# Hybrid decoder layer on 8 cores: last token tile in one transfer, softplus grouped, sample sums later, one up unit moved

**Profile.** One profiled execution on the slowest core, in us unless ns is written; L12 is line 12 of the kernel. 1 busy time (PEld: TensorE's weight loads), 2 busy tenths in 40 slices (PEclk: granted clock), 3 DMA queues, 4 the chain that ended last, 5 costly groups with the idle time before them and its releaser, 6 DMA issues.

```text
span 2030.9 us, 41865 instructions; the slowest of 8 cores (2009.9 to 2030.9 us)
## 1 busy us (share of the span) xinstructions
PE 1833.3 (90%) x14420; PEld 1240.5 (61%) x14420; DVE 997.2 (49%) x1949; ACT 661.3 (33%) x1426; POOL 570.8 (28%) x664
## 2 busy tenths in 40 slices
PE   4769888998887998869988999999999999999996
PEld 3546566675555676646655666666666666666554
DVE  4857677766776574662426142332414233231345
ACT  3535566664554544345433100101010100101031
POOL 5531565654446655332000020201111020100011
PEclk9889999999999998889999999999999999999887
DMA  9575334233333345342767656555655646454537
GB/s 223 179 146 97 61 75 87 56 67 69 79 76 80 60 96 132 67 84 54 169 132 162 104 94 115 86 123 79 124 88 100 109 84 115 76 103 73 95 51 140
DMA packets 152730, 203.55 MB, mean 100 GB/s; under 512 B 49840, under 2 KB 137136, under 8 KB 137520
## 3 DMA queue, kind: packets, MB, share of 16 engines
q0 software_dynamic: 19952, 112.79, 34.6%
q1 hardware_dynamic: 125664, 83.87, 15.6%
q10 hardware_dynamic: 6912, 4.20, 0.7%
HBM read 270.37 MB, written 38.27 MB: 152 GB/s over the span
## 4 chain that ended last, share of the span: by engine, by line
PE 74%; DVE 7%; DMA 6%; issue 5%; ACT 4%; POOL 2%; DVEq 0%; ACTq 0%; SPq 0%; another core or an unknown queue 0%; POOLq 0%
PE pb L1215 48%; PE pb L1071 14%; DMA arena<-xp 2%; DVE arena L1357 2%; PE pb L1175 2%; DMA arena<-xm 2%; PE pb L1173 2%; PE pb L1177 1%; PE pb L1049 1%; PE pb L1106 1%; DMA arena<-xr 1%; DVE arena L1378 1%; DVE arena L1542 1%; DMA arena<-sc_vT 1%; ACT arena L1861 0%
## 5 line engine op out<-in xcount | busy, mean ns | idle before, releaser
L1215 PE MATMUL pb<-hT,wbuf 128*128 128x347 bf16 (+1 forms) x3296 | 492.1, 312 | 0.0
L1215 PEld LDWEIGHTS pb<-hT,wbuf 128*128 128x128 bf16 x3296 | 322.9, 98 | 164.7
L1215 PE MATMUL pb<-arena,wbuf 128*128 128x347 bf16 (+3 forms) x2688 | 409.4, 314 | 0.0
L1071 PE MATMUL pb<-arena,wbuf 128*128 128x350 bf16 (+5 forms) x1920 | 345.1, 322 | 26.2 <-DVE arena L1357 16.1
L1215 PEld LDWEIGHTS pb<-arena,wbuf 128*128 128x128 bf16 x2688 | 263.8, 99 | 137.8
L1916 ACT ACTIVATE arena<-pb 128x347 bf16<-128x347 f32 (+1 forms) x192 | 88.0, 460 | 696.0 <-PE pb L1215 696.0
L1659 DVE TENSOR_TENSOR arena<-arena,pb 128x347 f32<-128x347 f32 (+2 forms) x320 | 166.3, 520 | 230.4 <-PE pb L1215 230.4
L1071 PEld LDWEIGHTS pb<-arena,wbuf 128*128 128x128 bf16 x1920 | 178.2, 100 | 118.2 <-issue 38.6
L1647 DVE TENSOR_TENSOR arena<-arena 128x347 bf16<-128x347 bf16 (+1 forms) x192 | 68.3, 363 | 350.7 <-ACT arena L1916 350.7
L1071 PE MATMUL pb<-hT,wbuf 128*128 128x344 bf16 (+2 forms) x928 | 154.0, 323 | 32.1 <-DVE arena L1357 23.5
L1973 POOL DMA_DIRECT2D wbuf<-w_units x65 | 37.7, 582 | 463.6 <-PE pb L1215 397.9
(11 more groups left out here) (265 smaller groups left out, 2290.0 us busy)
## 6 DMA issues: line engine op xcount, KB each, us to landing
wbuf<-w_units POOLq DMA_DIRECT2D x65, 1024.0 KB, 10.4
wbuf<-w_dunits POOLq DMA_DIRECT2D x28, 1024.0 KB, 10.3
arena<-xp SPq DMA_DIRECT2D x8, 1024.0 KB, 30.5
arena<-xm SPq DMA_DIRECT2D x8, 1024.0 KB, 39.2
hT<-st_gdn SPq DMA_DIRECT2D x16, 512.0 KB, 5.1
arena<-st_gdn SPq DMA_DIRECT2D x16, 512.0 KB, 4.8
o_gdn_s<-arena SPq DMA_DIRECT2D x16, 512.0 KB, 4.7
y_main<-arena POOLq DMA_DIRECT2D x8, 768.0 KB, 13.0
```

The costliest lines, as they stand in the source:

```text
L1071: ins = e.matmul(out=bk[:, 0:s["w"]], lhsT=weights(s["unit"])[0][:, kc * 256 + s["j"] * 128:kc * 256 + (s["j"] + 1) * 128], rhs=src[:, kc, ...
L1215: ins = e.matmul(out=pb[b["pb"]][:, 0:n], lhsT=w_[:, kc * cols + s["j"] * 128:kc * cols + (s["j"] + 1) * 128], rhs=r_[:, kc, c0:c0 + n], s ...
```

**Starting point.**

| what | before |
|---|---|
| time, median of 3 runs | 2028.48 us (2028.29 to 2072.76) |
| profiled execution, its own time | 2032.47 us |
| its span (slowest core, core 4) | 2030.9 us |
| TensorE busy | 1833.3 us, 90% |
| VectorE, ScalarE, GpSimd busy | 997.2, 661.3, 570.8 us |
| chain that ended last | TensorE 74%, VectorE 7%, DMA 6%, issue 5%, ScalarE 4% |
| idle of TensorE in 100 to 150 us | 15.5 of 50 us |
| idle of TensorE in 800 to 900 us | 23.7 of 100 us |
| idle of TensorE in 1050 to 1100 us | 11.5 of 50 us |
| idle of TensorE in 1100 to 1150 us | 3.0 of 50 us |
| idle of TensorE in 1350 to 1950 us | 0.0 of 600 us |

**Computes.**

```python
h = _rmsnorm(x, norm_pre_mix)
proj = h @ w_in                       # q, k, v, gate, a, b, u
xp = jnp.concatenate([conv_buf, qkv_in], axis=1)
conv = sum(conv_w[j] * xp[:, j:j + L] for j in range(CONV_W))
qkv = silu(conv);  q, k = l2norm(q) * 128 ** -0.5, l2norm(k)
beta = sigmoid(b)
g = -exp(a_log) * softplus(a + dt_bias)
o_a, s_new = chunked delta rule (prompt, 8 heads x 128) or one step of it (sample)
o_a = _rmsnorm(o_a, norm_gdn_out) * silu(gate)
pooled = wsum / cnt - u               # 4 groups x 256 channels, windows 2, 4, 8, 16
o_b = einsum('blgc,gcd->blgd', pooled, w_pool) * pool_scale
x = x + _rmsnorm(concatenate([o_a, o_b]) @ w_out, norm_post_mix)
hm = _rmsnorm(x, norm_pre_mlp)        # D_MODEL 2048, D_FF 8192
ff = square(relu(hm @ w_up)) @ w_down
x = x + _rmsnorm(ff, norm_post_mlp)
```

**Patch.**

- Tile 15 is loaded by one transfer from a tensor that holds its 144 columns side by side (2304 values per partition in one piece), in place of one of 16 columns and one of 128 columns into the same buffer.
- In the second half the softplus of the main tokens and that of the sample tokens run together: two Tanh, two Exp, two Ln, and one wait each way between ScalarE and VectorE. The schedule's model has a step for each part of it.
- `os` comes after four and `sp` after ten blocks of the output projection, and the sums `dl`, `pl012`, `pl3` on VectorE come later.
- Group 1's first up unit does its token blocks 0 and 1 ahead of group 0's block 2, and the sum of squares of block 2 (`mid_ss(2)`) follows block 16 of the list in place of block 12.

```diff
-                if nu == 20:
-                    block(None, "os", 1, 0, 0, 0)
...
-    block(None, "sp", 1, 0, 0, 0)
...
             block(wo[n8], "o", 0, n8 * 2 + j, j, 0)
+            no += 1
+            if no == 4:
+                block(None, "os", 1, 0, 0, 0)
+            if no == 10:
+                block(None, "sp", 1, 0, 0, 0)
...
-    ups(0)
+    ups(0, [(u4, j, b) for b in H2 for u4 in range(4) for j in H2])
     for G in range(8):
         if G < 7:
-            ups(G + 1)
+            wup.append([unit("up", base["up"] + (G + 1) * 4 + u4) for u4 in range(4)])
+            if G == 0:
+                ups(1, [(0, j, b) for j in H2 for b in H2])
+                ups(0, [(u4, j, 2) for u4 in range(4) for j in H2])
+            ups(G + 1, [(u4, j, b) for u4 in range(4) for j in H2 for b in range(3) if G or u4 or b == 2])
...
-             (sn + 4, 0): ["plr"], (rl + 2, 0): ["dl"], (os_ + 2, 0): ["finA"], (os_ + 4, 0): ["fin"], (u3 + 4, 0): ["pl012"], (t0 + 1, 0): ["ssl", "pl3"]}
+             (sn + 4, 0): ["plr"], (ko + 1, 0): ["dl"], (os_ + 2, 0): ["finA"], (os_ + 3, 0): ["pl012"], (os_ + 4, 0): ["fin"], (t0 + 1, 0): ["ssl"], (os_ + 5, 0): ["pl3"]}
...
-                if i == 12:
+                if i == 16:
                     mid_ss(2)
...
-            def sc(k):
+            def sc(half):
+                e.wait_ge(ab_d, (1, 5)[half])
+                for k in ks:
+                    e.activation(out=part(bet, k), in_=p[:, :, 8:16], func=AF.Tanh, scale=0.5).then_inc(ab_a, 1)
+                for k in ks:
+                    e.activation(out=part(gG, k), in_=part(gG, k), func=AF.Exp).then_inc(ab_a, 1)
+                e.wait_ge(ab_a, (2, 10)[half])
+                for k in ks:
+                    e.activation(out=part(gG, k), in_=part(gG, k), func=AF.Ln, bias=1.0).then_inc(ab_a, 1)
...
             for p in range(8):
-                if p < 6:
-                    relu(UP[4 + p])
+                relu(UP[4 + p])
                 x1_sq(2, p)
             rsqrt(2, MH[2])
-            for s in UP[10:]:
+            for s in UP[12:]:
                 relu(s)
...
-                if i == 15:
-                    e.dma_start(out=xv(i)[:, :, 128:WT], in_=xt_d.ap()).then_inc(n_x[XB[i]], 16)
-                e.dma_start(out=xv(i)[:, :, 0:128], in_=xm_d.ap()[i - 8]).then_inc(n_x[XB[i]], 16)
+                e.dma_start(out=xv(i), in_=(xl_d.ap() if i == 15 else xm_d.ap()[i - 8])).then_inc(n_x[XB[i]], 16)
```

More of the change, by code:

```diff
@@ L220, in tables @@
         block(None, "pool", 1, g * 2 + dch, dch, b2)
-    block(None, "sp", 1, 0, 0, 0)
     wo = {}
+    no = 0
     for n8 in (3, 0, 1, 2, 4, 5, 6, 7):
@@ L284, in tables, with ups @@
         out.append(dict(bank=x["idx"], unit=wo[n8], f=n8 * 2 + j, j=j, b=b, new=(j == 0 and b == 1)))
[L286 to L291, removed]
+    wup = [[unit("up", base["up"] + u4) for u4 in range(4)]]
+    def ups(G, order):
         for u4, j, b in order:
-            x = group(ws[u4], st="up", i=len(up))
-            up.append(dict(bank=x["idx"], unit=ws[u4], G=G, fc=u4 * 2 + j, j=j, b=b, new=(j == 0 and b == 0)))
+            x = group(wup[G][u4], st="up", i=len(up))
+            up.append(dict(bank=x["idx"], unit=wup[G][u4], G=G, fc=u4 * 2 + j, j=j, b=b, new=(j == 0 and b == 0)))
     dws = []
@@ L507, in schedule @@
     rl = max(k for k, x in enumerate(kinds) if x == "r1")
+    ko = kinds.index("o")
     gx = max(k for k, x in enumerate(kinds) if x == "conv")
@@ L562, in nplace @@
             if i == 7:
-                flags.extend([("NH",), ("SC", 0), ("SG", 0)])
+                flags.extend([("NH",), ("SC", 0), ("SCM", 0), ("SG", 0)])
             if i >= 9:
@@ L566, in nplace @@
             if i == 15:
-                flags.extend([("AB", 1, 7), ("AB", 1, 8), ("SC", 1), ("SCS", 0), ("SG", 1)])
+                flags.extend([("AB", 1, 7), ("AB", 1, 8), ("SC", 1), ("SCM", 1), ("SG", 1)])
         return t
@@ L611, in schedule @@
                     run("d", t, 0.3)
[L612 to L615, removed]
+                elif x[0] == "SC":
+                    run("d", t, 0.4)
+                    hold["SCM"] = run("a", free["d"], 4.0 if x[1] == 0 else 5.0) + HOP
+                elif x[0] == "SCM":
+                    hold["SG"] = run("d", t, 0.5) + HOP
                 else:
@@ L676, in build_program @@
     xp_d = dt_in("xp", [8, 128, 16, 128])
-    xm_d = dt_in("xm", [8, 128, 16, 128])
-    xt_d = dt_in("xt", [128, 16, 16])
+    xm_d = dt_in("xm", [7, 128, 16, 128])
+    xl_d = dt_in("xl", [128, 16, WT])
     xr_d = dt_in("xr", [128, 16, NM])
@@ L998, in sg @@
             def sg(half):
-                e.wait_ge(ab_d, (2, 5)[half])
+                e.wait_ge(ab_d, (2, 6)[half])
                 bk = pb[(3, 7)[half]]
@@ L1278, in _ @@
                         ff(s, hT, 16, 256)
-                    e.wait_ge(f_sq, (G + 1) * 24)
+                    e.wait_ge(f_sq, (G + 1) * 24 if G else 28)
                     rows(G)
@@ L1327, in norm_sc, with sc_part, scm @@
                 ins.then_inc(n_h, 1)
-            def sc(k):
+            def sc_part(k):
                 t0, ns, c, r = ((0, 8, 0, 128), (8, 8, 0, 128), (16, 1, 128, 16))[k]
[L1331 to L1339, removed]
+                return gG[0:r, t0:t0 + ns, :], bet[0:r, t0:t0 + ns, :], pb[4 if k == 0 else 6][0:r, c:c + 16 * ns].rearrange("p (s c) -> p s c", c=16), ns, r
+            def sc(half):
+                e.wait_ge(ab_mm, half + 1)
+                for k in ((0,), (1, 2))[half]:
+                    g_, b_, p, ns, r = sc_part(k)
+                    e.tensor_tensor(out=g_, in0=p[:, :, 0:8], in1=rbc[0:r, RB_DT:RB_DT + 8].unsqueeze(1).to_broadcast([r, ns, 8]), op=ALU.add).then_inc(ab_d, 1)
+            def scm(half):
+                e.wait_ge(ab_a, (3, 12)[half])
+                for k in ((0,), (1, 2))[half]:
+                    g_, b_, p, ns, r = sc_part(k)
+                    e.tensor_tensor(out=g_, in0=g_, in1=nalog[0:r, :].unsqueeze(1).to_broadcast([r, ns, 8]), op=ALU.mult).then_inc(ab_d, 1)
+                    e.tensor_scalar(out=b_, in0=b_, scalar1=0.5, scalar2=0.5, op0=ALU.mult, op1=ALU.add).then_inc(ab_d, 1)
             def f(k, q):
@@ L1573, in _ @@
                     sc(it[1])
-                elif it[0] == "SCS":
-                    sc(2)
+                elif it[0] == "SCM":
+                    scm(it[1])
                 elif it[0] == "SG":
@@ L1711, in norm_sq @@
                 uses = [x for x in range(i + 1) if XB[x] == XB[i]]
-                e.wait_ge(n_x[XB[i]], 16 * len(uses) + (16 if i == 15 else 0))
+                e.wait_ge(n_x[XB[i]], 16 * len(uses))
                 if i >= 2:
@@ L1726, in sample, with sc @@
                     e.activation(out=rso, in_=rso, func=AF.Exp, scale=-0.5).then_inc(s_ac, 1)
[L1728 to L1737, removed]
+            def sc(half):
+                ks = ((0,), (1, 2))[half]
+                part = lambda t, k: ((t[:, 0:8, :], t[:, 8:16, :], t[0:16, 16:17, :])[k])
+                e.wait_ge(ab_d, (1, 5)[half])
+                for k in ks:
+                    c, ns, r = ((0, 8, 128), (0, 8, 128), (128, 1, 16))[k]
+                    p = pb[4 if k == 0 else 6][0:r, c:c + 16 * ns].rearrange("p (s c) -> p s c", c=16)
+                    e.activation(out=part(bet, k), in_=p[:, :, 8:16], func=AF.Tanh, scale=0.5).then_inc(ab_a, 1)
[4 more added lines that the diff above has]
+                    e.activation(out=part(gG, k), in_=part(gG, k), func=AF.Ln, bias=1.0).then_inc(ab_a, 1)
             def sg(half):
@@ L2261, in _prep @@
     w_abc = w_in[:, 4096:4112].reshape(16, 128, 16).transpose(1, 0, 2)
-    blocks = lambda x, w: np.ascontiguousarray(x.reshape(8, w, 16, 128).transpose(0, 3, 2, 1))
+    blocks = lambda x, w: np.ascontiguousarray(x.reshape(-1, w, 16, 128).transpose(0, 3, 2, 1))
     shared = dict(w_abc=np.ascontiguousarray(w_abc), w_units=w_units, w_dunits=np.ascontiguousarray(w_dunits), w_pool=f("w_pool")[0], pvec=pvec)
@@ L2279, in _prep @@
         m = dict(shared)
-        m.update(xp=blocks(pre, 128), xm=blocks(own[0:TP], 128), xt=feat(own[TP:]), xr=feat(own), stT=stT, spw=spw, rows_bc=np.broadcast_to(rows, (128, RB)).copy(),
+        m.update(xp=blocks(pre, 128), xm=blocks(own[0:TP - 128], 128), xl=feat(own[TP - 128:]), xr=feat(own), stT=stT, spw=spw, rows_bc=np.broadcast_to(rows, (128, RB)).copy(),
                  st_gdn=f("state_gdn")[0, c * TS:(c + 1) * TS], st_conv=f("state_conv")[0, c * TS:(c + 1) * TS].reshape(TS * 3, 3072),
```

**Outcome.** Change in run time: -1.2%.

| what | before | after |
|---|---|---|
| time, median | 2028.48 us (3 runs) | 2001.96 us (1998.95 to 2006.24, 4 runs) |
| ratio to before, 95% interval | 1 | 0.9877 [0.986, 0.9894] |
| profiled execution, its own time | 2032.47 us | 2003.24 us |
| its span, slowest core | 2030.9 us (core 4) | 2001.6 us (core 3) |
| TensorE busy | 1833.3 us, 90% | 1818.6 us, 91% |

The kernel became faster by 1.2%, about 25 us (0.0123 of 2028.48). In a later comparison the same pair gave 0.990 [0.988, 0.9921], about 20 us. All ratios leave out executions in which the cores of one die ran at a lower granted clock than the others; the profiled execution of one kernel, the sample blocks alone, was such a one, and of it only the four cores of the other die are read.

A forecast was written before the change was run, and what follows sets the result against it. TensorE, busy 90% of the span, was taken to set the end. Terms of minus 15, minus 3, minus 2 and 0 sum to minus 20 on 2028.48, so 2008 us, range 1995 to 2024.

The forecast's parts named there:

- The transfer: Last token tile: one transfer in long pieces lands early and removes nearly all of TensorE's 15.81 us idle, minus 15 us.
- Nothing behind it is timed by other transfers than those that shift along: Behind the last tile's landing: no other transfer sets the time, so the minus 15 us should reach the end.
- the traffic of the other queues: Last tile's landing: held by other queues, not small pieces, and rebuilt order adds waits: about 2034 us; no separate chance given.
- The grouped softplus: Softplus: one VectorE return trip and two 1.28 us table loads leave ScalarE; TensorE idles 3.95 us behind it: minus 3 us.
- The later sample sums: Before the last pooling blocks, TensorE waits 11.24 us; five closing operations, an estimated 1.4 us, are little of it: minus 2.
- The moved up unit: MLP, idle 2.96 us before group 0's block 2: the sum of squares moves back equally and a relu wait appears: 0.
- The new wait for the relu: MLP: the fifth bank's relu now stands behind the root on ScalarE, a new wait of about 2.4 us.

The follow-up runs named there:

- the sample blocks alone: The kernel before with `os` and `sp` among the output projection's blocks and the later sums `dl`, `pl012`, `pl3`, nothing else: ratio 1.0001 [0.9986, 1.0016].

**Why the prediction came near and which step failed.**

The forecast was 2008 us, 20 us or 1.0% less, within 2%; measured were 2001.96 us, 1.2% less. The direction and the range held, in part by luck: one term was far too small and another was counted in full where the two overlap. Its terms:

- The transfer was to give 15 us: with it alone the kernel took 0.9916 of the time before, 17 us less. That TensorE's idle 15.81 us behind the landing would vanish and reach the end was right. The clock was left out: behind the wait the granted clock was 0.50 from 140 to 155 us. "Nothing behind it is timed by other transfers than those that shift along" was wrong for the traffic beside it. The forecast's sum took the landing as something that only the small pieces set; its own rival, the traffic of the other queues, had a part. Weight loads on another queue took 67.3% of the DMA engines' time from 110 to 150 us (core 4).
- The grouped softplus was to give 3 us. This is the step that failed: the softplus edit alone gave 14 us (ratio 0.9933). It failed twice. First, "takes one return trip to VectorE and two table loads out of ScalarE" holds for the second half, but the price was TensorE's idle 3.95 us and no more. The way from the last tile's square to the first lane (the delta rule's first step) became 8 us shorter, 54 in place of 62: the order of the program now lets TensorE do 156 and not 145 quarters of blocks ahead of the product that needs the softplus, so the wait is gone and the low clock behind it too. Second, the same edit cuts VectorE's part of the first half in two, which was not read at all. That cut alone gave 8 us (ratio 0.996): VectorE no longer stood 2.34 us behind ScalarE's table load, TensorE was busy 18.9 in place of 16.4 of the 20 us from 80 to 100 us, a weight load was issued at 101 and not at 110 us, and the last tile, still in two transfers, was squared 8.7 us sooner (median of the cores).
- The terms were added as if apart. Alone the transfer and the softplus edit give 17 and 14 us, 31 together, and the whole change 20 to 25, since both shorten the same wait for the last tile. With all the rest in place the transfer is worth about 5 us (0.990 against 0.9926 without it, with overlapping intervals). The two errors, a term too small by 11 and an overlap of 6 to 11, nearly cancel, and so the sum came out near: luck, and not the mechanism.
- The later sample sums were to give 2 us: alone they gave nothing (ratio 1.0001). The wait ahead of the last pooling blocks did fall, from 11.24 to 8.65 us, more than the estimated 1.4; the step that missed is that the blocks and sums cost nothing at their new place. From the last pooling block to the end of the output projection the kernel with this move alone takes 96.9 to 99.7 us, 92.3 to 93.8 before.
- The moved up unit was to give 0: from the first sum of squares behind the output projection to the first of the end it is 922.5 us after (1901.8 less 979.3) and 922.7 before (1929.2 less 1006.5). The new wait for the relu was put at about 2.4 us and is 2.29; it takes the place of the 2.96 us. No run has this part alone.

The main cause of the gain is TensorE's lost time in the first 200 us: the first lane starts at 188.7 us in place of 213.1. Some 16.5 of these 24.4 us are the wait of the projection for the last token tile, which is squared at 133.4 us in place of 149.9, and about 8 are the wait and the low clock behind the second half's softplus. The late tile has two causes. The greater one is its small pieces: with the one transfer alone it is squared at 132.9 us. The other is the weights that were loaded beside them because VectorE stood in the softplus of the first half: with that mended alone it is squared at 141.2 us. The second rests on the weight loads' times in the traces and not on a run that moves only them, and it is not the whole of it: with the loads issued at the same times the small pieces landed after 10 to 13 us on some cores and after 26 to 30 us on others, and what decides between the two stays open.

ScalarE's table loads took 1.28 us each. The Trainium skill ("ScalarE: Activation LUTs", section "What ACT_TABLE_LOAD costs") gives the same figure and a drain of about 1.4 us more for every switch. Here the trace disagrees with the drain: on core 4 before, an ACTIVATE ended at 171.29 us, the load began at 171.31 and the next ACTIVATE at 172.61, so 1.3 us in all, and the measurement decides.

**What to carry to other kernels.**

Where a late transfer is seen in a profile, look at what the other queues load in the same microseconds and why just then: a wait of 2.3 us on an engine that seemed idle enough had moved a weight load by 9 us into the path of the tile. Look at all cores before a cause is called found: one core can be the best of eight. Two edits that shorten one wait are not to be added; price the second with the first in place. A wait of TensorE is priced with the low clock behind it. An edit that groups or splits steps is read in every place where it applies, not in the one that the rows of interest show, and blocks that are moved out of a crowded stretch are priced at their new place too.

**What the runs showed of the hardware that was not expected.**

A transfer of 128 KB in 2048 pieces took 32.6 to 35.4 us to land beside the weight loads, on all eight cores before. Where one of these loads had been issued 9 us sooner (the softplus edit alone) it took 11.4 to 12.6 us on three cores and 26.3 to 30.3 us on five, at the same issue times; nothing here shows why. The pieces and everything else on that queue together were 14.1% of the engines' time from 110 to 150 us (core 4 before). The next issue on the same engine was held for 28.26 to 30.35 us meanwhile, so that the cost of small pieces appears in the row of the transfer behind them and not in their own (0.68 us). TensorE's clock came back late: behind its idle 15.81 us, the projection's matmuls from 151.78 us took 4.19 us for 16, against 2.50 us for 16 at full clock (at 90.83 us), and the granted clock was 0.50 of full, the lower of the two levels, in the stretch from 150 to 155 us. Before, core 4:

```profile
140.00:145.00 5.00, 0.00 (x0) 0.00 (x0) 0.00 (x0) 0.00 (x0) 0.00 (x0) 0.50 1.04 251
145.00:150.00 5.00, 0.00 (x0) 0.00 (x0) 0.40 (x1) 3.06 (x4) 0.78 (x1) 0.50 0.10 29
150.00:155.00 5.00, 3.22 (x12) 1.76 (x13) 4.58 (x7) 1.35 (x3) 3.78 (x2) 0.50 0.08 21
155.00:160.00 5.00, 5.00 (x74) 3.80 (x73) 4.58 (x11) 1.52 (x3) 2.07 (x4) 0.97 0.11 37
```
